# Selected-block attention placed between the tiles of its own projections

## The diff under test

The ten tiles come in another order: compressed keys, compressed values, selected keys, windowed keys, two query tiles, selected values, windowed values, and the last two query tiles. The weights are laid out in that order. The compression goes behind the fourth tile, the gates behind the fifth. Units of attention go behind tiles: scores of unit 0 behind the seventh, of units 1, 2 and 3 behind the eighth, ninth and tenth, with some flips (F) and outputs (O); the scores of units 4 to 7 and the rest follow the last tile. Heads are written to a second place (hh2, hl2), since the projection still reads hh and hl. The counter of ready heads is raised every two heads, not once at the end.

```diff
+NSA_TILES = [4, 5, 6, 8, 0, 1, 7, 9, 2, 3]
+NSA_BEHIND = {6: "S0", 7: "S1 F0", 8: "S2 F1 O0", 9: "S3 F2 O1",
+              10: "S4 S5 F3 O2 S6 F4 O3 S7 F5 O4 F6 O5 F7 O6 O7"}
+NSA_BEHIND = {i: [(w[0], int(w[1])) for w in NSA_BEHIND.get(i, "").split()] for i in range(11)}
...
-    parts += [up(g["nsa_w_in_2"][0][:, :2560]), up(g["nsa_w_out_2"][0])] + mlp(0)
+    parts += [up(g["nsa_w_in_2"][0][:, :2560])[NSA_TILES], up(g["nsa_w_out_2"][0])] + mlp(0)
...
-POST_TILES = {"nsa": (0, 1, 2, 3, 4, 6, 8), "moba": tuple(i for i, j in enumerate(SB_TILES) if j < 8)}
+POST_TILES = {"nsa": tuple(i for i, j in enumerate(NSA_TILES) if j not in (5, 7, 9)), "moba": tuple(i for i, j in enumerate(SB_TILES) if j < 8)}
...
-        if name == "nsa" and j == n:
-            steps += [("gate", 0), ("compress", 0)]
+        if name == "nsa" and j == 3:
+            steps += [("compress", 0)]
+        if name == "nsa" and j == 4:
+            steps += [("gate", 0)]
+        if name == "nsa":
+            steps += [(part, u) for what, u in NSA_BEHIND[j] if what == "S" for part in ("score", "score2")]
...
-_plan("att_nsa", 8 * 2, flip=8 * 2, out=8)
+_plan("att_nsa", 0, flip=8 * 2, out=8)
...
+        HEADS_AT = {"nsa": (hh2, hl2)}
+        CMP = areas(IN2 + 2 * C * S, 32)[0]
...
-        QKV_DONE = {"dilA": 1, "dilB": 2, "nsa": 3}
-        ROTATED = {p: 1 + max(i for i, (ch, _) in enumerate(PAIRS["moba"]) if ch // 2 % 4 == p) for p in range(4)}
+        QKV_DONE = {"dilA": 1, "dilB": 2}
+        NSA_ROTATED = {p: 1 + [ch for ch, _ in PAIRS["nsa"]].index(2 * p) for p in range(4)}
+        ROTATED = {p: POST0["moba"] + 1 + max(i for i, (ch, _) in enumerate(PAIRS["moba"]) if ch // 2 % 4 == p) for p in range(4)}
...
-                    linear(q, m, kind, parts_of=(version or name) if j == 0 else None, given_back="given_back" if name in HOISTED and j == 3 else None)
+                    linear(q, m, kind, parts_of=(version or name) if j == 0 else None, given_back="given_back" if name in HOISTED and j == 3 else None,
+                           at=HEADS_AT["nsa"] if name == "nsao" else (hh, hl))
...
-            def woven(name):
-                for (what, i), m in zip(WOVEN[name], range(LO[name], LO[name] + len(WOVEN[name]))):
-                    if what == "linear":
-                        linear(Q0[name] + i, m, lin_of(name)[i][3], parts_of=None if i else name)
-                    elif what == "sum":
-                        pe.wait_ge(ev("qk_sq"), POST0[name] + i + 1)
-                        mm(claim("lo", m), ones, Tb[0][:, 0:512], start=True, stop=True).then_inc(tile_ready["lo"], 1)
-                    elif what == "gate":
+            def selected_attention():
+                scores, flip, outs = attention("nsa")
+                lins, tiles = lin_of("nsa"), POST_TILES["nsa"]
+                tile_of = {j: m for j, q, m, kind in lins}
+
+                def evicted(j):
+                    pe.wait_ge(free("lo", tile_of[j]), tile_of[j] // 4 + 1)
+
+                def behind(i):
+                    if i - 1 in tiles:
+                        n = tiles.index(i - 1)
+                        pe.wait_ge(ev("qk_sq"), POST0["nsa"] + n + 1)
+                        mm(claim("lo", MSUM["nsa"][n]), ones, Tb[0][:, 0:512], start=True, stop=True).then_inc(tile_ready["lo"], 1)
+                    if i == 3:
+                        nsa_compress()
+                    if i == 4:
                         nsa_gate()
-                    else:
-                        nsa_compress()
+                        nsa_quarters()
+                    for what, u in NSA_BEHIND[i]:
+                        if what == "S":
+                            pe.wait_ge(ev("nsa_compressed"), 1)
+                            pe.wait_ge(ev("rotated"), NSA_ROTATED[u // 2])
+                            scores(u)
+                        elif what == "F":
+                            flip(u)
+                        else:
+                            evicted(7)
+                            evicted(9)
+                            outs(u)
+
+                for i, (j, q, m, kind) in enumerate(lins):
+                    linear(q, m, kind, parts_of="nsa" if i == 0 else None)
+                    behind(i)
+                behind(len(lins))
...
-            def nsa_compress_values():
...
+            def nsa_quarters():
...
-                        copy(hh[:, HEAD0[name] + h, :], tile("out", m)[:, 0:S]).then_inc(ev(name + "_hh"), 1)
+                        copy(HEADS_AT.get(name, (hh, hl))[0][:, HEAD0[name] + h, :], tile("out", m)[:, 0:S]).then_inc(ev(name + "_hh"), 1)
...
+                    if name == "nsa" and i == 3:
+                        compressed()
+                    if name == "nsa" and i == 4:
+                        gates()
+                    for what, u in (NSA_BEHIND if name == "nsa" else MOBA_BEHIND)[i]:
+                        {"S": exps, "F": flips, "O": out}[what](u)
+                if name == "nsa":
+                    done = max(u for i in range(10) for what, u in NSA_BEHIND[i] if what == "S")
+                    exps(done + 1)
+                    rooted(len(tiles) - 1)
+                    for u in range(done, 8):
+                        if done + 1 < u + 1 < 8:
+                            exps(u + 1)
+                        flips(u)
+                        out(u - 1)
+                    out(7)
+                prep(Q0[NEXT[name]] + 1)
+                act.sem_inc(src_ready, 4)
+                act.sem_inc(hh_ready, 4)
...
+                    high, low = HEADS_AT.get(name, (hh, hl))
+                    ins = tt(low[:, ch, :], tile("out", m)[:, 0:S], high[:, ch, :].bitcast(F32), SUB)
+                    if not is_dil(name) and u % 2:
...
+                    dve.sem_inc(ev("rotated"), 1)
+
+                masked, scaled, low_part = attention(name)
+                behind = NSA_BEHIND if name == "nsa" else MOBA_BEHIND
+                for j in range(n):
+                    scored = [u for what, u in behind[j] if what == "S"]
+                    if j < n - 1:
                         prep(Q0[name] + j + PREP)
+                    if name == "nsa" and j == 5:
+                        compressed()
+                    for u in scored:
+                        masked(u)
                     if j - 1 in tiles:
                         normed(tiles.index(j - 1))
                         turned(tiles.index(j - 1))
-                    if name == "nsa" and j == 8:
+                    if name == "nsa" and j == 1:
                         dve.wait_ge(ev("nsa_values"), 1)
                         blocks()
+                    for u in scored:
+                        scaled(u)
+                    for what, u in behind[j]:
+                        if what == "O":
+                            low_part(u)
                 if name == "nsa":
-                    compressed()
-                dve.sem_inc(ev("qkv_done"), 1)
+                    first = 1 + max(u for j in range(n) for what, u in behind[j] if what == "S")
+                    masked(first)
+                    normed(len(tiles) - 1)
+                    turned(len(tiles) - 1)
+                    for u in range(first, 8):
+                        if u < 7:
+                            masked(u + 1)
+                        scaled(u)
+                        low_part(u - 2)
+                    low_part(6)
+                    low_part(7)
+                prep(Q0[NEXT[name]] + 1)
...
+                dve.sem_inc(ev("nsa_compressed"), 1)
```

More of the change, by code:

```diff
@@ L707, in build @@
         order = ["norm_tm0", "ada0", "mix", "rwkv", "rwo", "moe0", "norm_tm1", "dilA", "ada4", "att_dilA", "dilB", "ada5", "att_dilB", "dilo", "moe1",
-                 "norm_at0", "norm_final", "nsa", "att_nsa", "nsao", "mlp0", "norm_at1", "sb", "sbo", "mlp1",
+                 "norm_at0", "norm_final", "nsa", "nsao", "mlp0", "norm_at1", "sb", "sbo", "mlp1",
                  "norm_at2", "conv", "convn", "convo", "mlp2", "norm_at3", "moba", "mobao", "mlp3"]
@@ L746, in build @@
         KCMP, VFOUR, FOUR = Tb[0][:, 512:640], Tb[0][:, 640:768], Tb[1][:, 512:544]
-        CMP = areas(AT1 + 5120 + 4096, 32)[0]
         VCMP = STD
@@ L817, in lin_of @@
             for j, (q, m) in enumerate(zip(range(Q0[name], Q0[name] + dict(ORDER)[name]), LIN[name])):
-                j = SB_TILES[j] if name in ("sb", "moba") else j
+                j = SB_TILES[j] if name in ("sb", "moba") else NSA_TILES[j] if name == "nsa" else j
                 tokens = ((name in ("dilA", "dilB") and j % 6 >= 4) or (name == "nsa" and j in (7, 9))
@@ L831, in build @@
         CS_N = 48
-        PAIRS = {"nsa": [(0, ("nsa_q", 0)), (2, ("nsa_q", 0)), (4, ("nsa_q", 0)), (6, ("nsa_q", 0)), (8, ("nsa_k", 0)),
-                             (12, ("nsa_k", 1)), (14, ("nsa_k", 2))],
+        PAIRS = {"nsa": [(2 * j, ("nsa_q", 0)) if j < 4 else {4: (8, ("nsa_k", 0)), 6: (12, ("nsa_k", 1)), 8: (14, ("nsa_k", 2))}[j]
+                         for j in NSA_TILES if j not in (5, 7, 9)],
```

(35 more changed lines are left out.)

## The computation

```python
q, kc, vc, ks, vs, kw, vw, gates = jnp.split(h @ w_in, np.cumsum(sizes).tolist(), axis=-1)
q = _apply_rope(_rms_norm(q.reshape(B, S, H, DH), q_gain), cos, sin)
kc, ks, kw = [_apply_rope(_rms_norm(k.reshape(B, S, G, DH), k_gain[i]), cos, sin)
              for i, k in enumerate((kc, ks, kw))]
gates = jax.nn.sigmoid(gates.astype(jnp.float32)).reshape(B, S, 3, G, HG)
kc = jnp.einsum('bnlgd,lde->bnge', kc[:, cidx] + cmp_pos[0][None, None, :, None, :], w_cmp[0])
vc = jnp.einsum('bnlgd,lde->bnge', vc[:, cidx] + cmp_pos[1][None, None, :, None, :], w_cmp[1])
...
p_c = _masked_softmax(jnp.einsum('bqghd,bngd->bqghn', qc, kc) * scale, ...)
p_s = _masked_softmax(jnp.einsum('bqghd,bqgmd->bqghm', qc, k_sel) * scale, ...)
p_w = _masked_softmax(jnp.einsum('bqghd,bkgd->bqghk', qc, kwc) * scale, m_w)
o = g[:, :, 0] * o_c + g[:, :, 1] * o_s + g[:, :, 2] * o_w
...
return out @ w_out
```

## The kernel as it stood

| what | value |
|---|---|
| time, median of 3 | 2661.91 us (2660.45 to 2664.34) |
| the profiled execution | 2668.7 us, span 2666.9 us |
| TensorE busy | 2539.4 us, 95% of the span |
| VectorE busy | 1514.5 us, 57% |
| ScalarE busy | 1101.6 us, 41% |
| chain that ended last | TensorE 79%, VectorE 11%, DMA 4%, ScalarE 3% |

### One profiled run, no edit

The page is one execution under the profiler, slowest core; times in us unless marked ns, Lnnn a source line. Parts: engine busy times, 40 slices in busy tenths (PEclk is TensorE's granted clock), DMA queues, the critical chain, the costliest instruction groups (busy, mean ns, idle before and its releaser), DMA issues.

```text
span 2666.9 us, 51131 instructions
## 1 busy us (share of the span) xinstructions
PE 2539.4 (95%) x21671; PEld 2148.3 (81%) x21671; DVE 1514.5 (57%) x2060; ACT 1101.6 (41%) x1620; POOL 168.8 (6%) x173
## 2 busy tenths in 40 slices
PE   7899999999999999999999999999999899999999
PEld 5877777755569898855569899999999689988998
DVE  5868874311145556411127666666666766677665
ACT  2556553211134444211125544455444354455443
POOL 0034440000000302000000000000002000000000
PEclk9999998999999999999999999999999999999999
DMA  8601123479977373359996045544554535543453
GB/s 347 262 2 52 65 82 137 190 296 404 415 272 274 122 255 125 158 219 403 420 377 221 33 166 182 188 145 154 182 184 158 148 137 181 187 143 121 175 180 124
DMA packets 75177, 525.73 MB, mean 197 GB/s; under 512 B 8802, under 2 KB 12002, under 8 KB 12258
## 3 DMA queue, kind: packets, MB, share of 16 engines
q1 hardware_dynamic: 73824, 513.13, 51.3%
q10 hardware_dynamic: 1154, 9.72, 0.9%
HBM read 518.28 MB, written 1.05 MB: 195 GB/s over the span
## 4 chain that ended last, share of the span: by engine, by line
PE 79%; DVE 11%; DMA 4%; ACT 3%; issue 2%; SPq 0%; POOL 0%; DVEq 0%; ACTq 0%; PEldq 0%
PE ps L1443 14%; PE ps L1398 8%; PE ps L1505 6%; PE ps L987 5%; PE ps L989 5%; PE ps L988 5%; PE ps L1399 4%; DMA ring<-in_stream 3%; PE ps L1509 3%; PE ps L1537 2%; PE ps L1543 2%; DVE arena L2426 2%; DVE wl L2426 2%; DVE arena L2432 2%; PE ps L1569 2%
## 5 line engine op out<-in xcount | busy, mean ns | idle before, releaser
L2426 DVE TENSOR_TENSOR wl<-ring,wh 128x2048 fp32r<-128x2048 f32 x244 | 561.8, 2303 | 339.7 <-ACT wh L1829 324.4
L1829 ACT ACTIVATE wh<-ring 128x2048 fp32r<-128x2048 f32 x244 | 466.4, 1913 | 421.6 <-PE ps L1399 209.7
L1398 PE MATMUL ps<-hx,wh 128*128 128x512 f32 x1024 | 362.5, 396 | 1.3 <-DVE wl L2426 1.3
L1829 ACT ACTIVATE arena<-ps 128x512 f32<-128x512 f32 (+3 forms) x293 | 155.2, 541 | 420.2 <-PE ps L989 153.6
L987 PE MATMUL ps<-hx,wh 128*128 128x256 f32 x1072 | 307.9, 287 | 12.1 <-DVE wl L2426 6.2
L988 PE MATMUL ps<-hx,wl 128*128 128x256 f32 x1072 | 303.8, 283 | 0.0
L989 PE MATMUL ps<-hx,wh 128*128 128x256 f32 x1072 | 303.7, 283 | 0.0
L1443 PE MATMUL ps<-hidh,wh 128*128 128x256 f32 x1024 | 290.4, 284 | 1.0 <-DVE hidl L2426 1.0
L1443 PE MATMUL ps<-hidl,wh 128*128 128x256 f32 x1024 | 289.8, 283 | 0.0
L1443 PE MATMUL ps<-hidh,wl 128*128 128x256 f32 x1024 | 289.7, 283 | 0.0
L1399 PE MATMUL ps<-hx,wl 128*128 128x256 f32 x1024 | 287.1, 280 | 0.0
(11 more groups left out here) (320 smaller groups left out, 4880.4 us busy)
## 6 DMA issues: line engine op xcount, KB each, us to landing
ring<-in_stream SPq DMA_DIRECT2D x378, 1024.0 KB, 4.9
under<-in_stream SPq DMA_DIRECT2D x76, 1024.0 KB, 9.9
spare<-in_stream SPq DMA_DIRECT2D x30, 1024.0 KB, 12.3
arena<-in_wcmp ACTq DMA_DIRECT2D x2, 2048.0 KB, 11.7
arena<-arena SPq DMA_DIRECT2D x48, 71.0 KB, 4.6
arena<-in_lora ACTq DMA_DIRECT2D x1, 2048.0 KB, 12.3
arena<-in_atm ACTq DMA_DIRECT2D x1, 1697.0 KB, 7.0
x<-in_xT SPq DMA_DIRECT2D x1, 1024.0 KB, 5.0
```

The source lines that it names most:

```text
L1398: mm(o.rearrange("p (a s) -> p a s", a=2), w[0], hx[:, :, k, :], start=k == 0, stop=False, skip_group_check=True)
L1829: return nc.scalar.activation(out, in_, ACT.Copy)
L2426: return v.tensor_tensor(out, a, b, op)
```

## Forecast, written ahead of the run

TensorE was taken to pace the projection and nearly the eight units, VectorE close behind; about 14 us of waits in place of 10 us won gives about 4 us more: 2666 us, between 2657 and 2674 us.

## On the chip

New time over old: 1.0064, so slower.

The changed kernel took 2677.97 us (median of 4 runs, 2675.41 to 2682.97), the kernel before 2661.18 us beside it: a ratio of 1.0064, 95% interval 1.0045 to 1.0083. Timed a second time it took 2674.11 us (9 runs) against 2665.44 us (25 runs), 1.0042 (1.0026 to 1.0058). So it is slower: the medians differ by 16.8 and 8.7 us, and the ratios stand for 17 and 11 us.

A forecast was written before the change was run, and what follows sets the result against it.

The forecast's parts named there:

- sign: Whole kernel: time rises by about 4 us; chances 0.2 faster, 0.42 no change within 0.2%, 0.38 slower.
- about 14 us of new waits: In the stage: waits added at units 0 and 1, unit 4, ahead of unit 6 and where VectorE paces, about 14 us.
- about 3 us at units 0 and 1: First units of attention: added waits of about 3 us, part of the 14 us.
- 2 to 3 us at unit 4: Unit 4's scores wait for the rotation before them, 2 to 3 us.
- 5 to 6 us for the row of scores, maxima, exponentials, root and rotation: Ahead of unit 6: these steps stand in a row, and flips and outputs behind wait too, 5 to 6 us.
- 3 us where VectorE paces the rest: Remaining units: VectorE, at some 4.5 us a unit, sets the pace and adds 3 us.
- unit 6 waiting for the last rotation: Behind the last tile: unit 6 needs the last query tile's norm and rotation, 3.7 us each on VectorE.
- about 10 us won: Stage of 121.0 us: TensorE idling of 3.7 and 2.4 us plus roughly 4 us of clock loss, about 10 us.
- about 4 us that the clock cost: Behind the gates and the compression: granted clock of about 0.8 costs roughly 4 us, an estimate, counted as winnable.

## Looking back

### Why the prediction was wrong: right in sign and in the waits, short by the clock

The forecast was a rise of about 4 us, to 2666 us: some 10 us that the stage loses to idling and to the clock would be won, and about 14 us of new waits would take their place. Measured were 2677.97 us against 2661.18 us, and 2674.11 against 2665.44 us in a second timing.

**Main cause.** Weaving the units between the projection tiles makes TensorE wait. It idles for 14.0 to 15.0 us in the stage, in two traces, against 6.0 us before. With the units woven and the tile order changed so that value tiles come last, it idled 10.1 us and took 1.0025 (1.0008 to 1.0041) of the time before. With that order, the early compression and the second place for the heads, but with the units behind the last tile again, it idled 6.7 us and took 0.9997 (0.9980 to 1.0014). So about half of the added idle time belongs to units behind tiles as such, and half, or somewhat more, to two query tiles at the end: 1.6 us of the 10.1 us is a wait of unit 0's output for the last value tile, which that order itself makes.

**The waits were sized well.** About 14 us were forecast, and 15.0 and 14.0 us of idling were there. Counted were about 3 us at units 0 and 1 (2.56 us measured, at unit 0), 2 to 3 us at unit 4 (2.25 us), 5 to 6 us for the row of scores, maxima, exponentials, root and rotation (5.15 and 4.2 us), and 3 us where VectorE paces the rest (3.5 and 3.4 us at the flips).

**The place of the longest wait was one unit off.** The forecast had unit 6 waiting for the last rotation. What stood still was the second half of unit 5's scores, for a bank (one of four places that the tiles take in turn): the sum of squares of the last query tile held it until ScalarE's root, which stood behind unit 4's exponentials. The shared bank was not in the forecast, so that the size matched there is partly luck.

**The step that failed** is the term "about 10 us won". It counted about 4 us that the clock cost, estimated from a granted clock near 0.8, as saved. They were not. The half-clock stretches cost 4.7 us of the stage before and 5.7 and 5.6 us in the two traces after: one in the projection tile behind the gates, where half clock now falls on full-width work, and two at the new waits. With that term gone, the forecast is 14 us in place of 6, a rise of about 8 us. In the first trace the stage grew by 11.1 us: 9.0 us of idle time, 1.0 us of clock and 1.1 us of work. A straight line through the runs of each kernel, time against mean clock and read at 0.982, gives 2675.4 to 2677.3 us against 2667.5 us, 8 to 10 us slower. What half clock costs the stage differs from trace to trace: with the last root taken earlier, and the same 14.0 us of idle time, one trace lost 1.5 us. So the saving can come in one execution; the mistake was to count it as sure.

**Could the clock be the main cause?** The sums of the stage speak against it: in the two traces of the changed kernel it grew by 11.1 and 9.8 us, of which idle time is 9.0 and 7.9 us and the clock 1.0 and 0.9 us. The trace without the weave lost 6.1 us to the clock, and that kernel was no slower than the one before. Filling the waits with products that nothing reads does not settle it. The clock cost of the stage fell to 1.7 and 3.4 us, but waiting and filling together took 22.4 and 17.7 us in place of 14.0 to 15.0 us, and the stage took 133.9 and 131.8 us, against 130.6 and 131.9 us unfilled.

**Could a better order at the end undo the loss?** With the last root, norm and rotation ahead of unit 4's exponentials and maxima, the wait of 5.15 us went, a wait of 4.07 us came at unit 4's flip, and idle time stayed at 14.0 us. VectorE's rotation now ran ahead of the maxima that the flip hangs on, so the delay moved. That no other order would do better is not shown.

**What stays open.** The first timing shows +17 us, the second +9 to +11 us; the stage explains about 10. Runs of the kernel before follow the clock at about 2.2 us for each 0.001 of its mean. In the second timing the changed kernel's mean is 0.0006 lower (0.9826 against 0.9832), worth some 1.3 us; in the first it is 0.981, and the runs beside it have no clock on record. Whether the weave causes this, or which runs were drawn, is not settled. Nor was a kernel run with two query tiles last and no weave, so what that order costs alone is not shown.

### What to carry to other kernels

Before putting a unit of work between the tiles of the engine that sets the pace, follow one unit through all engines. Here its chain of maxima, exponentials and scaling (2.3, 2.5 and 1.8 us) was as long as a tile (6.6 us with a sum of squares), and a hand-over that came late held up all that stood behind it in TensorE's fixed order. Do not count time lost to the clock as won unless a trace shows that it goes with the change; here the half clock behind the gates moved along with them and fell on a wide projection tile. Where a wait is named, look also at who holds the bank that the waiting tile will claim.

### What the runs showed of the hardware

The clock fell also where TensorE showed no idle time. From 1437.86 to 1442.10 us of the first trace after, it was busy throughout, with 24-column products of the gates and small ones of the compression; the granted clock was then 0.50 from 1443 to 1445 us, in the tile that followed, and 1.00 again by 1446 us. A row from there gives its length, the busy time of TensorE, its weight load, VectorE, ScalarE and GpSimd, the granted clock (0.50), the DMA share and GB/s.

```profile
1443.30:1443.80 0.50, 0.50 (x5) 0.50 (x4) 0.49 (x2) 0.00 (x0) 0.00 (x0) 0.50 0.38 131
```

Of the seven traces with the gates behind the fifth tile, five show a stretch of half clock there; those with the last root first and with the value tiles last (woven) show none. A wait of 2.56 us was followed by half clock in one trace of the changed kernel and not in the other. Full stretches showed 1.00 or 0.50, that is 2.4 or 1.2 GHz. The Trainium skill's page "TensorE: Matmul & The Clock Gate", section "What's actually happening", states that there are these two levels and that the point of change varies from run to run of one kernel; the traces agree, and the scatter of the times (2656.54 to 2674.07 us in 25 runs of one kernel) goes with the mean clock.
